# First blocks taken in turn, norm weight spread on chip, key transposes in bursts, exponential table loaded ahead, v sums on ScalarE

**Profile.** The page is one execution under the profiler, slowest core; times in us unless marked ns, Lnnn a source line. Parts: engine busy times, 40 slices in busy tenths (PEclk is TensorE's granted clock), DMA queues, the critical chain, the costliest instruction groups (busy, mean ns, idle before and its releaser), DMA issues.

```text
span 1728.0 us, 29645 instructions; the slowest of 8 cores (1721.9 to 1728.0 us)
## 1 busy us (share of the span) xinstructions
PE 1545.1 (89%) x10778; PEld 757.3 (44%) x10778; DVE 892.1 (52%) x1501; ACT 748.5 (43%) x1100; POOL 157.5 (9%) x311
## 2 busy tenths in 40 slices
PE   1999988999978788899999999699699999999998
PEld 1566644444433343435344354354244444444443
DVE  2777710015776876787958679438811111111333
ACT  2767612100256777888888981551111111110111
POOL 1222221000010000000000001000011110000000
PEclk9999999999998899999999999899799999999999
DMA  8887536433141111011010115811056664442332
GB/s 192 270 265 241 169 71 110 77 61 62 26 74 21 24 31 37 20 38 20 19 38 4 35 20 95 211 62 25 14 109 123 122 122 74 74 74 63 145 146 98
DMA packets 41676, 150.34 MB, mean 87 GB/s; under 512 B 5672, under 2 KB 6203, under 8 KB 35134
## 3 DMA queue, kind: packets, MB, share of 16 engines
q0 software_dynamic: 28032, 89.68, 27.4%
q1 hardware_dynamic: 13504, 58.76, 10.6%
HBM read 194.01 MB, written 25.18 MB: 127 GB/s over the span
## 4 chain that ended last, share of the span: by engine, by line
PE 75%; DVE 12%; issue 4%; ACT 4%; DMA 2%; POOL 1%; DVEq 0%; SPq 0%; ACTq 0%; POOLq 0%
PE psall L812 23%; PE psall L1103 7%; PE psall L890 7%; PE psall L852 7%; PE psall L1094 7%; PE psall L686 6%; DVE arena L1623 5%; PE psall L978 3%; PE psall L961 3%; PE psall L962 3%; PE psall L868 3%; DMA arena<-wkvki 2%; PE psall L687 2%; ACT arena L1204 1%; PE psall L658 1%
## 5 line engine op out<-in xcount | busy, mean ns | idle before, releaser
L812 PE MATMUL psall<-arena 128*128 128x512 bf16 x1824 | 442.3, 378 | 1.7 <-DVE arena L1397 1.2
L1623 DVE TENSOR_SCALAR_CACHE_REDUCE arena<-arena 128x512 uint8<-128x512 f32 (+7 forms) x128 | 334.3, 2612 | 14.9 <-DVE arena L1628 1.0
L1204 ACT ACTIVATE arena<-psall 128x1024 bf16<-128x1024 f32 x288 | 282.9, 1026 | 67.8 <-PE psall L852 66.6
L890 PE MATMUL psall<-arena 128*128 128x512 bf16 x768 | 217.2, 391 | 2.3 <-ACT arena L1227 1.3
L852 PE MATMUL psall<-arena 128*128 128x512 bf16 x576 | 178.6, 395 | 35.2 <-ACT arena L1204 33.4
L1771 DVE TENSOR_TENSOR arena<-psall,arena 128x512 f32<-128x512 f32 x64 | 41.3, 686 | 281.8 <-PE psall L1095 281.8
L1219 ACT ACTIVATE arena<-psall 128x512 bf16<-128x512 f32 x288 | 169.1, 597 | 22.4 <-PE psall L962 6.1
L686 PE MATMUL psall<-arena 128*128 128x512 bf16 x512 | 144.8, 383 | 14.6 <-ACT arena L1147 10.8
L812 PEld LDWEIGHTS psall<-arena 128*128 128x128 bf16 x1824 | 116.3, 96 | 86.9 <-issue 3.6
L1287 ACT ACTIVATE arena<-psall 128x512 f32<-128x512 f32 x32 | 19.1, 597 | 304.9 <-PE psall L819 304.9
L819 PE MATMUL psall<-arena 128*128 128x1 bf16 x891 | 147.4, 165 | 0.0
(11 more groups left out here) (283 smaller groups left out, 1753.3 us busy)
## 6 DMA issues: line engine op xcount, KB each, us to landing
arena<-x_all SPq DMA_DIRECT2D x40, 1024.0 KB, 7.1
arena<-wfm POOLq DMA_DIRECT2D x80, 512.0 KB, 5.7
arena<-wout POOLq DMA_DIRECT2D x16, 512.0 KB, 6.1
y_own<-arena POOLq DMA_DIRECT2D x8, 1024.0 KB, 4.2
spill<-arena SPq DMA_DIRECT2D x24, 256.0 KB, 5.6
arena<-spill SPq DMA_DIRECT2D x3, 2048.0 KB, 11.6
knew<-arena POOLq DMA_DIRECT2D x32, 128.0 KB, 4.1
vnew<-arena POOLq DMA_DIRECT2D x32, 128.0 KB, 5.3
```

The lines of the kernel that those rows point to most:

```text
L812: pe.matmul(ps[pa + hf][:, 0:512], lhsT=w3[:, c, :], rhs=hT3[:, c, hf * 512:(hf + 1) * 512], start=(c == 0), stop=(c == 15))
L890: pe.matmul(ps[banks[hf]][:, 0:512], lhsT=w3[:, c, :], rhs=hT3[:, c, hf * 512:(hf + 1) * 512], start=(c == 0), stop=(c == 15))
L1204: act.activation(out=Rb[n % 4], in_=psall[:, pa * 512:(pa + 2) * 512], func=AF.Relu).then_inc(idx_act.sem, idx_act.up(n))
L1623: v = done(dve.tensor_scalar(out=jnk3[:, 0:span], in0=accs[i % 2][:, 0:span], scalar1=TC[:, k:k + 1], scalar2=None, op0=ALU.is_ge, op1=ALU ...
```

**Timings so far.**

| what | value |
|---|---|
| time, median of 3 runs | 1741.64 us (1733.19 to 1741.96) |
| profiled execution, own time | 1729.0 us |
| its span (slowest core) | 1728.0 us |
| TensorE busy | 1545.1 us, 89% |
| VectorE busy | 892.1 us, 52% |
| ScalarE busy | 748.5 us, 43% |
| chain that ended last, by engine | TensorE 75%, VectorE 12%, ScalarE 4%, DMA 2% |

**Task.**

```python
h = rmsnorm(x, norm_g) @ w_in            # split into q, k, v, q_idx, w_idx, k_idx, z_a, u, v_b, z_b, g_a, g_b
score = einsum('bths,bth->bts', relu(q_idx . k_idx), w_idx)   # 16 index heads
_, idx = top_k(score, 256)               # causal keys of each query
o_a = softmax_attention(q, k[idx], v[idx])
u, v = gelu(u), layernorm(gelu(v_b), ln_g, ln_b)
o_b = u * (tril(W_s[g]) @ v + b[g])      # per chunk of 128 positions, 8 groups
mix = sigmoid(g_a) * ((o_a * silu(z_a)) @ w_proj_a) + sigmoid(g_b) * ((o_b * silu(z_b)) @ w_proj_b)
y = rmsnorm(x + mix @ w_out)
```

**Change tried.** There are six edits. (1) The first three blocks go through norm, transposes and copies in turn, and `t16(1)` on TensorE follows the first product. (2) The norm weight is loaded as one row, spread over the partitions by four products with a row of ones, and copied from PSUM by VectorE and ScalarE; the key positions are loaded after block 5, and the key penalty is computed at block 6. (3) The 16 index key transposes of a unit come two per step in steps 0 to 3 and 8 to 11. (4) A small exponential is placed ahead of each block's exponentials. (5) The transposes of attention output come two pairs later in `idx_block`, and after the first tail unit at the end; the tail units use other banks. (6) In the gMLP layer norm the sum comes with the GELU and the squares from ScalarE; VectorE multiplies by the weight first and scales and adds in one pass.

```diff
 # SP
-        sp.dma_start(out=gbc, in_=g_in_d.partition_broadcast(128))...
+        sp.dma_start(out=g_row, in_=g_in_d)...
...
-        sp.dma_start(out=kposb, in_=kpos_d.partition_broadcast(128))...
         for p in range(NX, NB):
             load_x(p)
+            if p == NX + 1:
+                sp.dma_start(out=kposb, in_=kpos_d.partition_broadcast(128))...
 # PE
+        pe.wait_ge(in_const[1].sem, in_const[1].at("g"))
+        for j in range(4):
+            ins = pe.matmul(ps[4 + j][:, 0:512], lhsT=ones_row, rhs=g_row[:, j * 512:(j + 1) * 512], start=True, stop=True)
+        ins.then_inc(tr_pe.sem, tr_pe.up("g"))
         t16(0)
-        t16(1)
         for b in range(NB):
             kv_mm(b)
+            if b == 0:
+                t16(1)
...
-                ins = pe.transpose(out=psb[7][:, t * 128:(t + 1) * 128], in_=kib[ch % 2][:, c * 128:(c + 1) * 128], identity=ident)
-                if t == 7:
+                if t < 4:
+                    for t2 in (2 * t, 2 * t + 1):
+                        ins = pe.transpose(out=psb[7][:, t2 * 128:(t2 + 1) * 128],
+                                           in_=kib[ch % 2][:, (8 * half + t2) * 128:(8 * half + t2 + 1) * 128], identity=ident)
+                if t == 3:
                     ins.then_inc(smp_pe.sem, smp_pe.up(("kt", 2 * ch + half)))
...
-                if m == 0 and i >= 2:
+                if m == 2 and i >= 2:
                     att_out(i - 2, 1)
-                if m == 2 and i >= 2:
+                if m == 4 and i >= 2:
                     pe.wait_ge(att_dve.sem, att_dve.at((i - 2, 1, "c")))
...
-                att_out(i - 1, 1)
-                pe.wait_ge(att_dve.sem, att_dve.at((i - 1, 1, "c")))
                 for s in range(16 * tail_unit, 16 * 24):
+                    if s == 16 * (tail_unit + 1):
+                        att_out(i - 1, 1)
+                    if s == 16 * (tail_unit + 2):
+                        pe.wait_ge(att_dve.sem, att_dve.at((i - 1, 1, "c")))
                     fill_step(s)
 # ACT
+        act.wait_ge(tr_pe.sem, tr_pe.at("g"))
+        for j in (2, 3):
+            ins = act.copy(out=gbc[:, j * 512:(j + 1) * 512], in_=ps[4 + j][:, 0:512])
         front(0)
+        t16(0)
         front(1)
+        t16(1)
         front(2)
-        t16(0)
-        t16(1)
...
         def exps(i):
+            act.activation(out=tbl[:, i:i + 1], in_=epsc[:, 0:1], func=AF.Exp)
...
+            for hf in range(2):
+                ins = act.activation(out=gvb[0:nparts, hf * 512:(hf + 1) * 512], in_=ps[banks + hf][0:nparts, 0:512], func=AF.Gelu,
+                                     accum_out=stat[0:nparts, sidx + hf:sidx + hf + 1])
+            ins.then_inc(gm_act.sem, gm_act.up((event, "gv")))
+            act.wait_ge(gm_act.sem, gm_act.at((event, "gv")))
+            act.wait_ge(gm_dve.sem, gm_dve.at((event, "mu")))
+            act.activation(out=junkv[0:nparts, :], in_=gvb[0:nparts, :], func=AF.Square, bias=stat[0:nparts, sidx + 2:sidx + 3],
+                           accum_out=stat[0:nparts, sidx + 3:sidx + 4]).then_inc(gm_act.sem, gm_act.up((event, "sq")))
 # DVE, layernorm
-            v = done(dve.reduce_sum(out=s1, in_=src, axis=AX.X))
-            v = done(dve.tensor_scalar(out=mu, in0=s1, scalar1=1.0 / 1024, ...))
-            dve.tensor_scalar(out=tmp, in0=src, scalar1=mu, op0=ALU.subtract)...
-            v = done(dve.scalar_tensor_tensor(out=junkv[0:nparts, 0:1024], in0=tmp, scalar=1.0, in1=tmp, ..., accum_out=s2))
+            dve.tensor_scalar(out=nmu, in0=stat[0:nparts, sidx:sidx + 1], scalar1=stat[0:nparts, sidx + 1:sidx + 2], scalar2=-1.0 / 1024,
+                              op0=ALU.add, op1=ALU.mult).then_inc(gm_dve.sem, gm_dve.up((event, "mu")))
+            v = done(dve.scalar_tensor_tensor(out=tmp, in0=src, scalar=nmu, in1=gbc[0:nparts, 0:1024], op0=ALU.add, op1=ALU.mult))
+            dve.wait_ge(gm_act.sem, gm_act.at((event, "sq")))
...
-            v = done(dve.scalar_tensor_tensor(out=tmp, in0=tmp, scalar=rs, in1=gbc[0:nparts, 0:1024], op0=ALU.mult, op1=ALU.mult))
-            dve.tensor_tensor(out=dst, in0=tmp, in1=gbc[0:nparts, 1024:2048], op=ALU.add)...
+            dve.scalar_tensor_tensor(out=dst, in0=tmp, scalar=rs, in1=gbc[0:nparts, 1024:2048], op0=ALU.mult, op1=ALU.add)...
```

More of the change, by code:

```diff
@@ L157, in emit @@
     ones_b = small(o, 256); o += 256
+    ones_row = small(o, 512, F32, parts=1); o += 512
+    tbl = small(o, 64, F32); o += 64
     assert o <= BASE, o
@@ L202, in emit @@
     hs_f = buf(80, 8 * KB, F32, parts=1)
+    g_row = hs_f
     wbuf2 = [buf(172.5 + i * 4, 4 * KB) for i in range(3)]
@@ L433, in unit_banks, with unit_col @@
     def unit_banks(f):
-        return (5, 6) if f < tail_unit or (f - tail_unit) % 2 == 1 else (0, 2)
+        if f < tail_unit:
+            return (5, 6)
+        return (0, 1) if (f - tail_unit) % 2 == 0 else (2, 3)
+    def unit_col(f):
+        return ps[7 if f < tail_unit else 6][:, 300 + f:301 + f]
     def steps_at(i, m):
         first, n, npairs = 16 * sum(units[:i]), max(0, 18 * units[i] - 2), 8 * (i + 1)
-        if m < 2:
+        m0 = 4 if i >= 2 else 2
+        if m < m0:
             return []
-        v = range(n * (m - 2) // (npairs - 2), n * (m - 1) // (npairs - 2))
+        v = range(n * (m - m0) // (npairs - m0), n * (m - m0 + 1) // (npairs - m0))
         return [first + 16 * (x // 18) + x % 18 for x in v if x % 18 < 16]
@@ L453, in sp_program @@
         load_x(0)
-        sp.dma_start(out=gbc, in_=g_in_d.partition_broadcast(128)).then_inc(in_const[1].sem, in_const[1].up("gbc"))
+        sp.dma_start(out=g_row, in_=g_in_d).then_inc(in_const[1].sem, in_const[1].up("g"))
         for p in range(1, NX):
@@ L460, in sp_program @@
         sp.dma_start(out=qrel, in_=qrel_d).then_inc(in_const[0].sem, in_const[0].up("qrel"))
-        sp.dma_start(out=kposb, in_=kpos_d.partition_broadcast(128)).then_inc(in_const[3].sem, in_const[3].up("kpos"))
         sp.dma_start(out=xs_f, in_=x_s).then_inc(in_xs.sem, in_xs.up(0))
@@ L465, in sp_program @@
             load_x(p)
+            if p == NX + 1:
+                sp.dma_start(out=kposb, in_=kpos_d.partition_broadcast(128)).then_inc(in_const[3].sem, in_const[3].up("kpos"))
         sp.wait_ge(kv_dve.sem, kv_dve.at("kvs"))
@@ L504, in pool_program @@
         pool.memset(tmask, 0.0)
+        pool.memset(ones_row, 1.0)
         pool.memset(identf, 1.0).then_inc(const_pool.sem, const_pool.up("one"))
@@ L611, in ln_pow @@
             nparts, sidx = stat_at
-            pool.wait_ge(gm_dve.sem, gm_dve.at((event, "var")))
+            pool.wait_ge(gm_dve.sem, gm_dve.at((event, "c")))
             pool.tensor_tensor(out=stat[0:nparts, sidx + 5:sidx + 6], in0=stat[0:nparts, sidx + 4:sidx + 5],
@@ L881, in fill_step @@
                     pe.wait_ge(smp_dve.sem, smp_dve.at("rows"))
-                if f == tail_unit:
-                    pe.wait_ge(fill_act.sem, fill_act.at((f - 1, 1)))
-                elif f > tail_unit + 1:
+                if f > tail_unit + 1:
                     pe.wait_ge(fill_act.sem, fill_act.at((f - 2, 1)))
@@ L890, in fill_step @@
                 pe.matmul(ps[banks[hf]][:, 0:512], lhsT=w3[:, c, :], rhs=hT3[:, c, hf * 512:(hf + 1) * 512], start=(c == 0), stop=(c == 15))
-            ins = pe.matmul(ps[7][:, 300 + f:301 + f], lhsT=w3[:, c, :], rhs=hsT[:, c:c + 1], start=(c == 0), stop=(c == 15))
+            ins = pe.matmul(unit_col(f), lhsT=w3[:, c, :], rhs=hsT[:, c:c + 1], start=(c == 0), stop=(c == 15))
             if c == 15:
@@ L957, in att_scores @@
                 pe.wait_ge(att_act.sem, att_act.at(n - 3))
-            if t == 2 and i == OWN - 1:
+            if t == 0 and i == OWN - 1:
                 pe.wait_ge(fill_act.sem, fill_act.at((23, 1)))
@@ L1030, in vb_mm @@
             if i >= 3:
-                pe.wait_ge(gm_act.sem, gm_act.at(("gv", i - 3)))
+                pe.wait_ge(gm_act.sem, gm_act.at((i - 3, "gv")))
             for hf in range(2):
@@ L1053, in pe_program @@
                 ins = pe.matmul(ps[2 + hf][0:1, 0:512], lhsT=hsT[:, c:c + 1], rhs=wv3[:, c, hf * 512:(hf + 1) * 512], start=(c == 0), stop=(c == 15))
-        ins.then_inc(gm_pe.sem, gm_pe.up("vbs"))
+        ins.then_inc(gm_pe.sem, gm_pe.up(("vb", "s")))
         att_out(OWN - 1, 1)
@@ L1058, in pe_program @@
             if i == 1:
-                pe.wait_ge(gm_act.sem, gm_act.at("gvs"))
+                pe.wait_ge(gm_act.sem, gm_act.at(("s", "gv")))
             if i == 2:
@@ L1078, in pe_program @@
             elif m == 0:
-                pe.wait_ge(gm_act.sem, gm_act.at(("gv", OWN - 1)))
+                pe.wait_ge(gm_act.sem, gm_act.at((OWN - 1, "gv")))
                 pe.wait_ge(gm_dve.sem, gm_dve.at((OWN - 1, "ob", 0)))
@@ L1147, in kT_out @@
             act.copy(out=kiT_all[:, tok], in_=psb[bKI][:, 512:640]).then_inc(kv_act.sem, kv_act.up((b, "t")))
+        act.wait_ge(tr_pe.sem, tr_pe.at("g"))
+        for j in (2, 3):
```

(48 more changed lines are left out.)

**Predicted.** Most of the kernel was taken as bound by TensorE, busy 89% of the span. Savings of 8 + 11 + 10 + 18 - 6 = 41 us off 1741.6 gave 1701, likeliest 1703 us, range 1687 to 1721 us.

**After the run.** Change in run time: -1.0%.

The changed kernel takes 1729.62 us against 1739.93 us before; the ratio is 0.9895, with a 95% interval of 0.9853 to 0.9938. That is 1% faster, where 2.2% was forecast, and 1729.62 us lies above the forecast range of 1687 to 1721 us. The same two kernels, compared again in another hour, gave 1710.67 us against 1729.31 us and nearly the same ratio: 0.9884 (0.9865 to 0.9902).

What follows compares the result with a forecast made beforehand.

Steps and rivals of the forecast that it cites:

- gMLP stage, 18 us saved: gMLP stage: sums on ScalarE and two fewer VectorE passes let TensorE set the pace, 67 us instead of 85, 18 saved.
- The last output copy behind one more unit, 6 us lost: Tail: the last output copy waits behind 32 more products, so the threshold search setting the end starts later, 6 us lost.
- Opening, 8 us saved: Opening: weights and blocks come some 4 us earlier, later key positions and earlier first copies give about as much, 8 us.
- Key transposes, 11 us saved: Index keys: a burst ending four steps earlier gives ScalarE's copy time, against waits of 12.2 us, 11 us saved.
- Attention loop, 10 us saved: Attention loop: output transposes two pairs later save about 6 us, the exponentials' table loaded ahead about 4.
- The way to a slower end: All eight blocks: delayed output copies hold up VectorE's search about 7 us each, 56 us, for about 1754 us; slower 0.02.

**Why the prediction was half right.**

The change is faster because of one edit. Giving the sum and the squares of the gMLP layer norm to ScalarE, alone in the kernel before, took it from 1729.48 to 1711.88 us (ratio 0.9904, 0.9889 to 0.9918); the changed kernel without that edit took 1725.58 us (ratio 0.9986, 0.9970 to 1.0002). The product of the two ratios is 0.9890, and the whole change measured 0.9895 and, repeated, 0.9884. The forecast of 41 us had 18 us from this edit and 23 us net from the others, and those 23 us are what failed. One term, 10 us for the attention loop, was wrong in its mechanism and gave nothing. Two more, 8 us for the opening and 11 us for the key transposes, gave 4.7 and 5.6 us as the mean of eight cores. And the spread of the cores was put at nothing: the sum gave the slowest core the same savings as all others. No run took the opening, the key transposes or the loop's part apart; their shares are read stage by stage from the profiles.

That the second comparison's 1710.67 us lies inside the forecast range of 1687 to 1721 us is luck. The forecast took 41 us off 1741.6 us, but the kernel before took 1729.31 us there, and 41 us off that is 1688 us.

- **gMLP stage, 18 us saved: right.** The forecast said that TensorE would pace the stage, at 67 us after the sample product instead of 85. It took 66.4 us on core 1, which kept its clock, and the stage shrank by 18.1 us as the mean of eight cores.
- **The last output copy behind one more unit, 6 us lost: right.** The stretch grew by 4.5 us, and with only these transposes put back it shrank by 4.9 us and the kernel took 1703.20 instead of 1710.67 us.
- **Opening, 8 us saved: mis-sized, it gave 4.7.** The forecast let the first product's weights and block 4's landing set the time. On core 1 the first product did start at 24.2 instead of 38.5 us, but it still had to wait for its last weights until 31.8 us, and three steps now follow it in turn: the transposes of block 1, ScalarE's copies of them, and its squares of block 2, whose transposes TensorE's program puts before the second product. The second product began at 41.3 us, 4.6 us sooner than before on that core (45.9).
- **Key transposes, 11 us saved: right in mechanism, 5.6 us in size, and uneven.** The 12.2 us of waits for ScalarE's copies went. Then TensorE waited for the gather of the keys itself, which the forecast never looked at. Every core needed 225.0 to 225.2 us for this stage before; changed, the cores needed 214.4 (core 5) to 224.7 us (core 0). The order of the eight cores by this length is their order by the wait for the gather, which was 3.3 us on core 5 and 7.9 us on core 0, up to 3.1 us at once. After that wait, from 258 to 262 us, core 0's granted clock was 0.50 of the full one, the lower level (1.2 GHz). Its mean over 40 us, in the changed kernel's second profile (TensorE's busy time is the first figure after the length, the clock third from the end):

```profile
core 0: us, PE busy (x) PEld busy (x) DVE busy (x) ACT busy (x) POOL busy (x), PEclk, DMA share, GB/s
230.00:270.00 40.00, 36.59 (x255) 18.91 (x259) 3.52 (x8) 8.42 (x10) 4.97 (x7) 0.91 0.47 67
```

Core 5, which waited 1.3 us at most, kept the full clock, 2.4 GHz:

```profile
core 5: us, PE busy (x) PEld busy (x) DVE busy (x) ACT busy (x) POOL busy (x), PEclk, DMA share, GB/s
230.00:270.00 40.00, 39.20 (x297) 20.66 (x298) 3.52 (x8) 9.96 (x12) 5.25 (x7) 1.00 0.52 89
```

Before, 12.2 us of waits of at most 0.8 us had left the clock at 1.00 in this stage. The metric counts the slowest core, so a saving that some cores don't get is mostly not a saving.

- **Attention loop, 10 us saved: wrong, it gave nothing** (531.1 to 531.6 us). The forecast took parts of two waits off a list as if each were time on the path: some 6 us for output transposes placed two pairs of index scores later, some 4 us for the exponentials' table loaded ahead. On core 1 (profile before, and the changed kernel's in the first comparison) the 14.7 us of waits for normalised rows became 4.2 us for the rows and 7.5 us for their copies, which TensorE also needs, two pairs later: block by block, waits of 4.1, 5.0 and 2.2 us for the rows became 2.4, 4.0 and 1.0 us for the copies. The waits for the relus of the index scores grew by 3.1 us (33.5 to 36.6 us), 14.8 us in all; why they grew was not tested. The exponentials' table load was rarely behind a wait: of the loads of the first seven blocks on core 2 before, only the first block's came after one, of 1.80 us. To the others ScalarE comes straight from the last unit's output, as its timeline shows (kernel before, core 2; start us, us):

```profile
789.03 1.09 ACT L1227 ACTIVATE arena<-psall 128x512 bf16<-128x512 f32 x2 [0.47 <-PE psall L891]
790.13 1.28 ACT L1219 ACT_TABLE_LOAD   x1
791.42 1.57 ACT L1219 ACTIVATE arena<-psall 128x512 bf16<-128x512 f32 x3
```

and in the changed one (second comparison, core 3):

```profile
780.03 1.08 ACT L1254 ACTIVATE arena<-psall 128x512 bf16<-128x512 f32 x2 [0.47 <-PE psall L910]
781.14 1.28 ACT L1233 ACT_TABLE_LOAD   x1
782.43 0.20 ACT L1233 ACTIVATE arena<-arena 128x1 f32<-128x1 f32 x1
782.54 1.55 ACT L1246 ACTIVATE arena<-psall 128x512 bf16<-128x512 f32 x3
```

The load stands at the same place between the same two neighbours; the only thing added is the 0.20 us. In the last block, behind the loop, where ScalarE does stand waiting for the mask, the load did come off the path, 1.3 us.

- **The way to a slower end, every output copy holding up the search, 56 us:** it happened once, in the tail, and not in the loop, which kept its length. The 1754 us put to it do not follow from the forecast's terms: 41 us off 1741.6 us and 56 us on give 1757 us.

Summed over the mean of eight cores, the stages give 23.2 us of the 41; the slowest core gets 18.0 of them between the two profiles (1728.0 to 1710.0 us), because the cores now spread more. That core, core 3, is 8.4 us behind the mean: 3.2 us of it in the key transposes and 4.9 us in the attention loop, which took it 536.5 us where the mean was 531.6 us. Its waits in the loop were like those of the fastest core (core 7, 529.4 us), but its TensorE was busy for 472.7 us instead of 463.9 us for the same products, at a mean granted clock of 0.94 instead of 0.96. All six profiles of kernels with the other edits have one such core, at 536.3 to 536.8 us; in the kernel before, and with the layer norm edit alone, no core was above 532.1 us. Why one core is slowed there is open. The key stage's part of the spread was read from the traces; no run with the gathers issued earlier was made.

In the first comparison's profile the slowest core gets none of the 41 us: four cores also ran at a clock of 0.81 for some 160 us. Without that, in the second comparison, the gain was 18.6 us, so the lowered clock isn't what halved it.

**What to carry to other kernels.**

A wait on the list is worth its length only if the releaser itself was free to be earlier: look at what the releasing engine did just before, and at the next supplier behind the one that is sped up. Moving an output copy later in one engine's program moves whatever another engine runs behind that copy; if that is the search that sets the end, it costs the whole delay. With a metric of the slowest of eight cores, forecast the spread too: the key stage, which all cores passed in the same time, gave up part of its gain when TensorE came to wait for a gather that landed at different times on different cores.

**What the runs showed of the hardware.**

In the first comparison's profile the granted clock of cores 2 and 3 fell to 0.81 at 1147 us, and that of cores 4 and 5 at 1151 us, each 5 to 7 us into its v products; all four came back to 1.00 at about 1309 to 1312 us, in the gated products. 0.81 is neither of the two levels, 1.2 and 2.4 GHz. Core 2's TensorE had been busy for 9.89 of 10 us in the stretch before it fell, so no pause explains it. Core 2, in stretches of 10 us (TensorE's busy time second, the clock third from the end):

```profile
1130.00:1140.00 10.00, 9.89 (x63) 4.48 (x61) 1.43 (x5) 2.35 (x4) 0.00 (x0) 1.00 0.01 2
1140.00:1150.00 10.00, 9.95 (x47) 4.57 (x48) 8.21 (x14) 5.05 (x11) 0.58 (x1) 0.94 0.78 254
1150.00:1160.00 10.00, 9.91 (x44) 4.31 (x44) 7.28 (x12) 3.75 (x8) 1.26 (x3) 0.81 0.02 9
...
1300.00:1310.00 10.00, 9.89 (x57) 4.49 (x57) 1.29 (x2) 1.09 (x2) 0.61 (x2) 0.83 0.73 133
1310.00:1320.00 10.00, 9.92 (x67) 4.74 (x67) 1.29 (x2) 1.09 (x2) 1.59 (x3) 1.00 0.74 125
```

A pair of products that takes 0.45 us on core 1 took 0.55 us on the four cores, and they ended 19 to 34 us behind the other four. The Trainium skill, page "TensorE: Matmul & The Clock Gate", section "Seeing it yourself", tells of a third state at 13/16 of the clock (0.8125), set by a limit on current for a whole die. The level agrees with the trace; the trace has it on one pair of cores of each die, with the other pair at 1.00. It isn't the changed kernel's alone: in one execution of the kernel before, beside the second comparison, the four cores of one die had a mean clock of 0.81 and took 1944 to 1952 us, the other die's 0.97 and 1722 to 1727 us. What sets it off is open: the changed kernel showed no such pair in the second comparison's profile.

A table load took 1.28 us in every row, and the next activation followed at once. The Trainium skill, page "ScalarE: Activation LUTs", section "What ACT_TABLE_LOAD costs", gives 1283 ns for the load, which agrees, and some 1380 ns more for a drain, which these rows don't show.
